# Regrouping the tiles of a decoder layer with gathered experts: two groups become three, and the later convolutions move to TensorE

**Trace summary.** How to read it: one execution, slowest core, us unless ns; L and a number is a source line. 1 busy time by engine, 2 the same in 40 slices (tenths; PEclk the granted TensorE clock), 3 DMA queues, 4 the chain that set the end, 5 groups by cost and what they waited for, 6 DMA issues and landing times.

```text
span 2000.0 us, 15645 instructions
## 1 busy us (share of the span) xinstructions
PE 1065.4 (53%) x5145; PEld 518.4 (26%) x5145; DVE 1146.8 (57%) x2827; ACT 210.4 (11%) x498; POOL 1149.3 (57%) x1198
## 2 busy tenths in 40 slices
PE   7789944846798768332233334763332424334344
PEld 7787522524485334100000000110000000000000
DVE  5836597888542355864447745665756566544420
ACT  3224102012003111100000000001000000100000
POOL 1502154865773333566666676666666666666764
PEclk9899977967698888755556565885565656565567
DMA  6776476985995656899999899999999999999997
GB/s 187 137 259 242 148 251 226 373 318 197 350 363 190 248 220 250 307 369 375 372 390 363 325 377 368 388 365 368 365 373 376 375 363 373 373 387 360 389 346 283
DMA packets 185928, 634.43 MB, mean 317 GB/s; under 512 B 31568, under 2 KB 31576, under 8 KB 185720
## 3 DMA queue, kind: packets, MB, share of 16 engines
q0 software_dynamic: 157248, 572.59, 75.8%
q1 hardware_dynamic: 28600, 60.84, 9.7%
HBM read 627.80 MB, written 5.16 MB: 316 GB/s over the span
## 4 chain that ended last, share of the span: by engine, by line
DVE 27%; POOL 26%; PE 18%; issue 13%; DMA 9%; another core or an unknown queue 5%; ACT 1%; POOLq 0%; ACTq 0%; DVEq 0%
POOL ring L584 15%; DVE ring L1252 8%; PE pp L616 7%; DVE region L1272 4%; DMA ring<-in_u_experts,expert_idx 4%; PE pp L625 4%; POOL w_ring L584 3%; PE y L849 3%; DVE w_ring L1252 2%; POOL act_T L584 2%; POOL x_normed L584 2%; DMA ring<-in_v_experts,expert_idx_by_token 2%; POOL keys_T L584 1%; DVE lists L1528 1%
## 5 line engine op out<-in xcount | busy, mean ns | idle before, releaser
L584 POOL DMA_INDIRECT ring<-in_u_experts,expert_idx x398 | 418.3, 1051 | 388.0 <-DVE ring L1252 179.1
L1252 DVE SCALAR_TENSOR_TENSOR ring<-ring,pa 128x1024 f32<-128x1024 f32 x253 | 301.6, 1218 | 190.3 <-DMA ring<-in_u_experts,expert_idx 160.2
L584 POOL DMA_INDIRECT ring<-in_v_experts,expert_idx_by_token x271 | 284.2, 1049 | 176.4 <-issue 75.0
L849 PE MATMUL pa<-ring,z_columns 128*32 128x512 f32 x500 | 204.8, 1026 | 223.7 <-DMA ring<-in_v_experts,expert_idx_by_token 55.9
L616 PE MATMUL pp<-act_T,w_ring 128*128 128x160 f32 (+3 forms) x1152 | 286.8, 410 | 54.2 <-ACT region L998 34.4
L849 PE MATMUL y<-ring,z_columns 128*32 128x512 f32 x640 | 215.0, 880 | 140.5 <-DMA ring<-in_v_experts,expert_idx_by_token 36.7
L616 PEld LDWEIGHTS pp<-act_T,w_ring 128*128 128x128 f32 x1152 | 190.9, 201 | 151.7 <-issue 97.3
L1252 DVE SCALAR_TENSOR_TENSOR ring<-ring,x_normed 128x1024 f32<-128x1024 f32 x145 | 171.8, 1218 | 65.7 <-DMA ring<-in_u_experts,expert_idx 64.1
L849 PE MATMUL y<-x_normed,z_columns 128*32 128x512 f32 x244 | 130.2, 856 | 82.7 <-DMA ring<-in_v_experts,expert_idx_by_token 80.6
L1252 DVE SCALAR_TENSOR_TENSOR w_ring<-w_ring,pa 128x1024 f32<-128x1024 f32 x105 | 125.7, 1218 | 76.0 <-DMA w_ring<-in_u_experts,expert_idx 55.7
L849 PE MATMUL pa<-x_normed,z_columns 128*32 128x512 f32 x168 | 118.7, 1030 | 90.3 <-DMA ring<-in_v_experts,expert_idx_by_token 83.7
(11 more groups left out here) (294 smaller groups left out, 1567.0 us busy)
## 6 DMA issues: line engine op xcount, KB each, us to landing
w_ring<-in_w_all SPq DMA_DIRECT2D x96, 512.0 KB
ring<-in_u_experts,expert_idx POOLq DMA_INDIRECT x398
ring<-in_v_experts,expert_idx_by_token POOLq DMA_INDIRECT x271
x_res<-in_x_prompt SPq DMA_DIRECT2D x4, 512.0 KB, 7.6
ring<-in_state_C SPq DMA_DIRECT2D x4, 512.0 KB, 7.3
out_C_s<-ring POOLq DMA_DIRECT2D x4, 512.0 KB, 8.9
out_y_p<-x_res SPq DMA_DIRECT2D x16, 128.0 KB
w_ring<-in_u_experts,expert_idx POOLq DMA_INDIRECT x117
```

The source lines that it names most:

```text
L584: pool.indirect_dma_start(out=slot[s], out_offset=None, in_=a["u_experts"] if kind == "u" else a["v_experts"], in_offset=bass.IndirectOffs ...
L849: ins = pe.matmul(yt[low:low + 32, half * 512:(half + 1) * 512], zcols[:, part % 2, lo:lo + 32], rhs, start=False, stop=True, skip_group_c ...
L1252: dve.scalar_tensor_tensor(out=slot[s], in0=slot[s], scalar=1.0, in1=xn[:, XN_SLOT[t], :] if t in XN_SLOT else xn_now, op0=ALU.mult, op1=A ...
```

**Timings so far.**

| What | Value |
| --- | --- |
| median of three runs (lowest, highest) | 2009.62 us (2008.48, 2018.11) |
| the profiled execution, and its span | 2001.7 us, 2000.0 us |
| TensorE, VectorE, GpSimd busy | 1065.4, 1146.8, 1149.3 us |
| gathers (the queue that software fills) | 572.59 MB |
| convolution of 384 columns on VectorE | 120 instructions, 65.0 us |
| convolution of 128 columns on VectorE | 120 instructions, 49.9 us |
| DMA busy share and rate, 1300 to 1700 us | 0.96, 370 GB/s |

**Computes.**

```python
p = rmsnorm(x) @ w_in                                   # q, k, v, o, gates, a, g
h = mlstm_chunkwise(q, k, v, i, f, C0, n0, m0) * sigmoid(o)
c = silu(group_norm(depthwise_conv31(a * sigmoid(g))))  # 512 channels, causal
x = x + concat([h, c]) @ w_out
xt = rmsnorm(x)
q = xt @ w_query                                        # 8 heads, two halves of 128
top16 of q1 @ keys1, top16 of q2 @ keys2, top16 of their sums -> experts, gate
act = gelu(einsum('nd,nhkd->nhk', xt, u_tab[experts]))
x = x + einsum('nhk,nhkd->nd', gate * act, v_tab[experts])
y = rmsnorm(x)
```

**Modification.**

- Three groups: tile 1; tiles 2 and 0; tiles 3 and 4. Each group loads its own 48 weight chunks. The widest group has 256 columns and not 416, so buffers shrink, and the sample's states get buffers of their own.
- The convolutions of groups 2 and 3 go to TensorE: for each of 31 taps ScalarE makes a diagonal of 128 x 128, and TensorE multiplies by it and accumulates in PSUM. GpSimd's convolution of the sample goes too. The convolution of tile 1 stays on VectorE.
- Attention uses two PSUM banks and the two of the projections; the normalised rows of prompt tiles have two banks throughout; the expert sums of all tiles share one pair.
- The order of each engine's instructions comes from a clock kept while the program is built: each step adds an assumed time, and dot products, routing, gates and expert sums are put in where that clock says that their data should be there.

The diff, cut to its core:

```diff
-IN = [(1, 0), (2, 3, 4)]
-OUT = [(1,), (2, 3, 4, 0)]
-IN_COL = [128, 0, 0, 128, 256]
-OUT_COL = [384, 0, 0, 128, 256]
-INW = [128 + NS, 384]
-OUTW = [128, 384 + NS]
-PROMPT_W = [128, 384]
-ACT_W = 384 + NS
-XN_SLOT = {1: 0, 0: 3}
+GROUPS = [(1,), (2, 0), (3, 4)]
+COL = [128, 0, 0, 0, 128]
+WIDTH = [128, 128 + NS, 256]
+PROMPT_W = [128, 128, 256]
+MAX_W = 256
...
-CONV_RUNS = [((0,), (1,), (2, 3)), ((0, 1), (2, 3))]
+CONV_RUNS = [(0, 1), (2, 3)]
...
-RING_U, RING_V = 6, 8
-EARLY_V = 1
-MORE_U, MORE_V = 5, 6
-EARLY_UNTIL = FIRST[2]
-WIDER_AT = FIRST[0] - PART
+TAP_SLOTS = 6
+RING_U, RING_V = 6, 6
+STATES_AT = FIRST[2] + PART
+WIDER_AT = FIRST[3] + 2 * PART
...
+    joining = {("u", STATES_AT): (1, 1), ("u", WIDER_AT): (MORE_U, MORE_V)}
...
+    for g in range(3):
+        t = GROUPS[g][0]
+        inputs(g)
+        if g == 0:
+            jobs.append(("gffn",))
+        project(g, 0, 16)
+        jobs.append(("cols", t))
+        project(g, 16, 18)
+        jobs.append(("kTr", t))
+        project(g, 18, 20)
+        if g:
+            jobs.append(("state", t))
+        project(g, 20, 24)
+        if g:
+            jobs.append(("conv", g, 0))
+        if g == 0:
+            jobs += [("dens", 1), ("mean", "first", 0), ("var", "first", 0), ("hT", 1)]
+        elif g == 1:
+            jobs += [("dens", 2), ("conv", 1, 1), ("hT", 2), ("conv", 1, 2), ("cols", 0), ("kTr", 0), ("conv", 1, 3), ("state", 0),
+                     ("mean", "second", 0), ("mean", "sample", 0), ("dens", 0), ("var", "second", 0), ("var", "sample", 0), ("hT", 0)]
+        else:
+            jobs += [("dens", 3), ("conv", 2, 1), ("hT", 3), ("conv", 2, 2), ("cols", 4), ("kTr", 4), ("conv", 2, 3), ("state", 4),
+                     ("mean", "rest", 0), ("mean", "rest", 1), ("dens", 4), ("var", "rest", 0), ("var", "rest", 1), ("hT", 4)]
+        outputs(g)
     return {name: n for n, name in enumerate(jobs)}
...
+ROUTE_AHEAD = 40.0
+DOT_SHARE = 1.0
+FIRST_GATHER, A_GATHER, LANDING, A_DOT, A_QUAD = 118.0, 1.36, 4.0, 1.31, 3.7
...
-        yps = ctx.enter_context(nc.psum_tensor("y", [128, D], f32))
-        pM = pA = pa[:, 0:512]
-        pK = pC = pa[:, 512:1024]
-        pB, pS = pa[:, 1024:1536], pa[:, 1536:2048]
-        y2 = pa[:, 0:1024]
-        xn_now = pa[:, 1024:2048]
-        Y = [yps, yps, y2, y2, yps]
-        DEC, DA, DB, DN = 16, 48, 52, 84
+        A0 = ctx.enter_context(nc.psum_tensor("a0", [128, 512], f32))
+        A1 = ctx.enter_context(nc.psum_tensor("a1", [128, 512], f32))
+        Y = ctx.enter_context(nc.psum_tensor("y", [128, D], f32))
+        xn_now = ctx.enter_context(nc.psum_tensor("x_normed", [128, D], f32))
+        pM = pA = A0
+        pK = pC = A1
...
-            pool.wait_ge(ld_conv, 16 * 6)
-            pool.wait_ge(ld_hist, 16)
-            pool.wait_ge(us_ready, len(CONV_RUNS[0]))
-            out = cv[0][:, :, 128:128 + NS].rearrange("p c (b t) -> p c b t", t=NT)
-            shape = [128, CC, NB, NT]
-            for j in range(TAPS):
-                tap = view(zcols[:, j % 2, :], 0, c=CC, b=NB, t=NT)
-                w = wdw[:, :, j].unsqueeze(2).unsqueeze(3).broadcast_to(shape)
-                step(pool.tensor_tensor(tap, us[:, :, :, j:j + NT], w, ALU.mult))
-                step.done()
-                so_far = out if j else bdw[:, :].unsqueeze(2).unsqueeze(3).broadcast_to(shape)
-                step(pool.tensor_tensor(out, tap, so_far, ALU.add))
-            step.done()
-            pool.memset(zcols[:, 0, :], 0.0).then_inc(conv_s_done, 1)
-            pool.memset(zcols[:, 1, :], 0.0).then_inc(conv_s_done, 1)
...
+            def late(step):
+                if step in LATE:
+                    pace.at(LATE[step])
+                    keep()
+            def made(name, us):
+                WHEN[name] = pace.now + us
+                keep(us)
+            def keep(us=0.0):
+                pace.now += us
+                while 4 * done[0] < TOTAL and v_time(4 * done[0] + 3) + 6.0 < pace.now:
+                    experts(done[0] + 1)
+                    pace.now += A_QUAD
+            def transposes(name, rows, block_of, count, us):
...
+            def conv(g, c):
+                pe.wait_ge(u_ready, len(CONV_RUNS) * g + c // 2 + 1)
+                if g == 1:
+                    pe.wait_ge(us_ready, c // 2 + 1)
+                    pe.wait_ge(ld_hist, 16)
+                p = job(("conv", g, c))
+                n = PROMPT_W[g]
+                for j in range(TAPS):
+                    k = ((g - 1) * CC + c) * TAPS + j
+                    pe.wait_ge(tap_made, k + 1)
+                    ins = pe.matmul(p[:, 0:n], tap_diag[:, k % TAP_SLOTS, :], up[:, c, j:j + n], start=(j == 0), stop=(j == TAPS - 1),
+                                    skip_group_check=True)
+                    if g == 1:
+                        ins = pe.matmul(p[:, n:n + NS], tap_diag[:, k % TAP_SLOTS, :], us[:, c, :, j:j + NT],
+                                        start=False, stop=(j == TAPS - 1), skip_group_check=True)
+                    if j < TAPS - 1:
+                        ins.then_inc(tap_used, 1)
+                    else:
+                        ins.then_inc(pp_full, 1)
+                    if j % 8 == 7:
+                        keep(3.6 if g == 1 else 5.0)
+                made(("conv", g, c), 3.2 if g == 1 else 4.4)
             def scores_in_chunk(t):
...
+            def keep(us=0.0):
+                pace.now += us
+                credit[0] += DOT_SHARE * us
+                while True:
+                    p = routed[0]
+                    if p < N_PART and not within[0]:
+                        t = tile_of(PART * p)
+                        part = p - parts_before(t)
+                        if group_of(t) < stage[0] and pace.now > DUE["u", PART * p] - ROUTE_AHEAD:
+                            within[0] = True
+                            routing(t, part)
+                            within[0] = False
+                            continue
+                    n = done[0]
+                    t = ORDER[finals[0]]
+                    if finals[0] < 4 and (WHEN["rows", t] + 4.0 < pace.now or n > LAST_U[t]):
+                        finals[0] += 1
+                        final(t)
+                        pace.now += 3.0
+                        continue
+                    if n < PART * routed[0] and DUE["u", n] <= pace.now and (credit[0] > 0 or stage[0] == 3):
+                        dot_products(n + 1)
+                        took_us = A_DOT + (4.0 if n in GATES_AT else 0.0)
+                        pace.now += took_us
+                        credit[0] -= took_us
+                        continue
+                    return
+            def until(us):
...
+            def taps(g, c):
+                n = WIDTH[g]
+                for j in range(TAPS):
+                    k = ((g - 1) * CC + c) * TAPS + j
+                    if k >= TAP_SLOTS:
+                        before = k - TAP_SLOTS
+                        chunk, tap = divmod(before, TAPS)
+                        if tap == TAPS - 1:
+                            filled(act, ("conv", 1 + chunk // CC, chunk % CC))
+                        else:
+                            act.wait_ge(tap_used, before - chunk + 1)
+                    A(tap_diag[:, k % TAP_SLOTS, :], ident[:, :], ACT.Copy, scale=wdw[:, c, j:j + 1]).then_inc(tap_made, 1)
+                    if j % 8 == 7:
+                        keep(3.6 if g == 1 else 5.0)
+                job = ("conv", g, c)
+                took(job)
+                A(cv[g][:, c, 0:n], bank(job)[:, 0:n], ACT.Identity, bias=bdw[:, c:c + 1]).then_inc(free(job), 1)
...
```

More of the change, by code:

```diff
@@ L124, in order_of_banks @@
 def order_of_banks():
[L126 to L144, removed]
@@ L145, in order_of_banks, with inputs, project, outputs @@
-    for head in range(PH):
-        jobs += [("query", 1, 2 * head), ("query", 1, 2 * head + 1), ("score", 1, 2 * head), ("score", 1, 2 * head + 1)]
+    jobs = []
+    def inputs(g):
+        jobs.extend(("xT", t, half) for t in GROUPS[g] for half in range(2))
+        jobs.append(("gates", g))
+    def project(g, lo, hi):
+        jobs.extend(("in", g, i) for i in range(lo, hi))
+    def outputs(g):
+        jobs.extend(("out", g, j) for j in range(N_OUT))
+        jobs.extend(("x2T", t, half) for t in GROUPS[g] for half in range(2))
+        for head in range(PH):
+            jobs.extend((kind, g, c) for kind in ("query", "score") for c in (2 * head, 2 * head + 1))
@@ L167 @@
[L167 to L170, removed]
+JOBS = list(BANKS)
+ALL = slice(0, CC)
+NORMS = {"first": (0, slice(0, 128), [(0, ALL)]), "second": (1, slice(0, 128), [(1, ALL)]),
+         "sample": (1, slice(128, 128 + NS), [(2, ALL)]), "rest": (2, slice(0, 256), [(3, slice(0, 2)), (4, slice(2, 4))])}
+ROUTE_AHEAD = 40.0
+DOT_SHARE = 1.0
+FIRST_GATHER, A_GATHER, LANDING, A_DOT, A_QUAD = 118.0, 1.36, 4.0, 1.31, 3.7
@@ L173, with dots_time, v_time, __init__ @@
+def dots_time(n):
+    return DOT_TIMES[min(n, TOTAL - 1) // 4]
```

(227 more changed lines are left out.)

1344 lines of the change are left out of this document (670 added, 674 removed).

**Outcome.** Run time went up by 13.8%.

The changed kernel takes 2293.38 us (median of 10 runs, 2271.14 to 2311.40) where the kernel before took 2012.57 us beside it: a ratio of 1.138 (95% interval 1.134 to 1.141). It is slower by 14%; the profiled execution took 2274.49 us. The ratio is of fast runs alone: some executions of a kernel are over 1.5% slower than its fastest, and two of these ten were.

A forecast was written before the change was run, and what follows sets the result against it. The prediction took DMA as the bound behind 800 us, with time to win only before: 2010 + 68 for weights - 196 of lost DMA time = 1882 us, and about 25 us of remaining loss gave 1905 us, range 1835 to 1985.

The forecast's parts named there:

- At most 196 us to win, 25 us of loss left: From 130 to 800 us the kernel before loses about 196 us against 370 GB/s; about 25 us of loss would remain.
- DMA sets the end, 1.42 us a gather: Behind 800 us DMA bounds the kernel, 1.42 us a gather at 372 GB/s; nothing in the change makes a gather cheaper.
- 200 us more TensorE work, hidden beside the gathers: Before tile 3 is routed, weights, convolutions and tile 2's earlier expert sums add 200 us to TensorE's 496 us busy.
- 68 us for the third pass over the weights: On the DMA bound, 48 more weight chunks of 512 KB, 25 MB, add 68 us at 370 GB/s.
- The way to the other side: Slower, chance 0.09: both seams lose as 600 to 800 us does, the fixed order waits for late gathers; 2155 us.

**Why the prediction was wrong.**

The main cause of the measured outcome is the order of the work: the order that the change fixes on TensorE and VectorE by an assumed clock. With the gather's assumed time raised from 1.36 to 1.85 us and the picks of the last stage made up to 64 dot products ahead, and nothing else touched, the ratio to the kernel before falls from 1.138 to 1.014. Alone, the slower clock gives 1.057 and the earlier picks 1.078.

The order isn't all of the miss. The prediction of 1905 us is a ratio of 0.948, and the kernel with this repaired order still stands 6.6 per cent above it. Leaving out 28 of the 31 taps of the convolutions on TensorE as well gives 0.978, so the load of the moved convolutions is a good half of that; the rest stays open.

- **At most 196 us to win, 25 us of loss left.** This is the step that failed. The prediction took 370 GB/s as full, counted the time that the kernel before loses against it, and let all but 25 us of that go once the groups were narrower; without any loss it had 1882 us. By the same sum the changed kernel loses 411 us: 202 from 131 to 1200 us, at 300 GB/s, and 209 from 1200 to 2100 us, at 284 GB/s. Put in for the 25, they give the measured 2293 us; that this closes so exactly is luck, since the sum leaves out both ends of the run. In the first of these stretches the kernel before had moved 298 GB/s, so nothing was won there at all: the seams, where the next group's first picks are needed, stood for 105 and 112 us without one gather issued. TensorE's order has all 84 expert sums that the issued gathers allow ahead of the second group's output projection, and all 244 ahead of the third's, so TensorE waited 284 us for v gathers between 131 and 1330 us with dense work behind it that needed none of them. GpSimd in turn waited 235 us there for ring places that those sums free, against 55 us in the kernel before; for places that VectorE's dot products free it waited 71 us, against 174. Tile 3's first gather came at 1330 instead of 1196 us; with the slower clock alone it came at 1216 us. The Trainium skill (Trainium Architecture — The Big Picture, Inside one NeuronCore) says that each engine has its own instruction stream and that engines meet only through semaphores. The trace agrees: just before 547 us TensorE stood idle for 7.43 us until a v gather had landed, with the second group's output projection further down its stream.
- **DMA sets the end, 1.42 us a gather.** Right as a bound, wrong as a forecast, and the other half of the same step. The kernel before held it behind 800 us; the prediction took for granted that the changed kernel would too, because nothing in the change makes a gather cheaper. It took 1.69 us a gather from 1700 to 1900 us, since VectorE made the picks of each part (32 gathers) too late, and GpSimd stood still for about 20 us at each of seven parts, 137 us in all. With the picks made earlier a gather took 1.42 us again, and from tile 3's first gather to the end it took 829 instead of 943 us.
- **200 us more TensorE work, hidden beside the gathers.** The size was near: TensorE was busy for 748 us from 130 to 1330 us, 252 more than the 496 us that the prediction started from. That it would be hidden was wrong. Skipping 28 of 31 taps took about 150 us off the changed kernel, and 72 us off the kernel with the repaired order. Even there DMA moved only 307 GB/s from 131 us to tile 3's first gather at 1234 us, which by the prediction's sum is a loss of about 188 us: with the order repaired, the 196 us are still not won. The kernel without those taps also leaves out work that the kernel before does (65 us of VectorE time), so its 0.978 doesn't show that three groups would pay with the convolutions left on VectorE.
- **68 us for the third pass over the weights.** As bytes the term stands, but it wasn't time of its own in this kernel. Leaving out seven eighths of these bytes gave 1.136 (1.133 to 1.139) where the change has 1.138 (1.134 to 1.141), and the second seam stood for 114 us as before: without the bytes DMA only idles longer. In the repaired order, where DMA is fuller, this wasn't measured.
- **The way to the other side.** The prediction named the mechanism, a fixed order waiting for gathers later than its assumed clock, gave being slower a chance of 0.09, and put it at 2155 us. That is 138 us short, because it had nothing for the stretch behind tile 3's first gather, which took 139 us more than before. The evidence to raise the chance was there: the clock assumes 1.36 us a gather, and the kernel before took 1.42 us with DMA full and no weights in flight. The full table of assumed dot product times in the change also jumps from 409 to 511 us and from 844 to 968 us, so even the plan had two stretches without a dot product.

Left open: what the shared bank pair, the smaller ring of v gathers and the narrower groups are worth each, and how the remaining 1.4 per cent divides between the convolutions, the third pass and those rings. With the repaired order GpSimd still waited 324 us before tile 3 for ring places that TensorE's sums free; no run had a larger ring.

**What to carry to other kernels.**

When a static order interleaves two streams, look at what stands behind each wait: a consumer placed ahead of the producer's real time stalls everything behind it. Here the stall came back on the queue that it waited for: GpSimd waited 235 us for places that the late sums free. A plan's assumed durations should come from the trace with all the traffic in flight; here one number, 1.36 us where 1.85 was near the trace, was worth 8 per cent. And a stage that was bound by DMA stays so only while the engine that makes the addresses stays ahead: with the picks late a gather took 1.69 us, with them early 1.42. Check the waits of the issuing engine, not its busy share.

**What the runs showed of the hardware.**

Gathers of 128 rows of 4 KB held 372 GB/s over 200 us at a DMA share of 0.97 on this one core, in the kernel before and again with the slower clock and the earlier picks. The Trainium skill (DMA: Bandwidth & Descriptors, Where 436 GB/s comes from) gives about 358 GB/s as the limit of HBM for a core, half of what it gives for a stack that serves two cores, and 368 as the vendor's figure. The measured rate lies slightly above both; the kernel ran on one core.
